# A pooling product in rounded parts and remainders, with its splits placed among the other work

## The diff under test

`zt` is split into a rounded part (ScalarE) and a remainder (VectorE), the averaging matrices are split once, in the last down projection of layer 0, and `mix` issues seven products of fp32r operands in place of three in float32. The first averaging matrix keeps a remainder; the other two are used rounded only. The root of layer 1's first norm stands ahead of the first weight copy of the stage, and VectorE does `mix_in` ahead of `keep_x`.

```diff
+        window_hi = hi[:, AHEAD, 0:GROUPS * 3 * P].rearrange("p (g t) -> p g t", g=GROUPS)
+        window_lo = lo[:, AHEAD, 0:GROUPS * P].rearrange("p (g t) -> p g t", g=GROUPS)
+        z_halves = [mid[:, 4 * n:4 * n + 4, :, :].rearrange("p k c t -> p (k c t)")
+                    .rearrange("p (c h d) -> p c h d", c=2, h=2) for n in range(2)]
...
# ScalarE, pooling stage
                     for g in range(GROUPS):
-                        prepare(S_POOL + g + AHEAD)
                         if g == 0:
                             row_root(N_MIX1)
+                        prepare(S_POOL + g + AHEAD)
+                        sc.wait_ge(job_emptied, J_POOL + g + 1)
+                        copy(z_halves[g % 2][:, 0], zt[g % 2]).then_inc(z_hi, 1)
+                        if g == 0:
                             take_x(T_POOL + 3, 3, V_MIX + DT)
# ScalarE, last down projection of layer 0
+                        if g.final and layer == 0 and m == 2 and i == 0:
+                            sc.wait_ge(windows_made, 2 * GROUPS)
+                            copy(window_hi, window).then_inc(window_split, 1)
# VectorE
+            def split_z(g):
+
+                ve.wait_ge(z_hi, g + 1)
+                Z = z_halves[g % 2]
+                V.tensor_tensor(Z[:, 1], zt[g % 2], Z[:, 0].bitcast(F32), ALU.subtract).then_inc(z_lo, 1)
...
                         if g > 0:
                             keep_z(g)
                             prepare(S_POOL + g + AHEAD)
+                            split_z(g)
+                            mix_in(g - 1)
                             if g > 1:
                                 keep_x(T_MIX + g - 2, g - 2, 1)
-                            mix_in(g - 1)
                         else:
...
                             keep_z(g)
                             prepare(S_POOL + g + AHEAD)
+                            split_z(g)
                             take_x(T_POOL + 3, 3, V_MIX + DT)
...
+                        if g.final and layer == 0 and m == 2 and i == 0:
+                            ve.wait_ge(window_split, 1)
+                            V.tensor_tensor(window_lo, window[:, :, 0:P], window_hi[:, :, 0:P].bitcast(F32),
+                                            ALU.subtract).then_inc(window_split, 1)
# TensorE
             def mix(g):
 
                 if g == 0:
-                    pe.wait_ge(windows_made, 2 * GROUPS)
-                pe.wait_ge(job_emptied, J_POOL + g + 1)
+                    pe.wait_ge(window_split, 2)
+                pe.wait_ge(z_lo, g + 1)
                 need(pe, x_mixed, g)
-                Z = zt[g % 2]
-                mm(aux[:, 0, :], window[:, g, 0:P], Z[:, 0, :], start=True, stop=True)
-                mm(aux[:, 1, :], window[:, g, 2 * P:], Z[:, 1, :], start=True, stop=False)
-                mm(aux[:, 1, :], window[:, g, P:2 * P], Z[:, 0, :], start=False, stop=True).then_inc(mix_done, 1)
+                Z = z_halves[g % 2]
+                mm(aux[:, 0, :], window_hi[:, g, 0:P], Z[:, 0, 0, :], start=True, stop=False)
+                mm(aux[:, 0, :], window_hi[:, g, 0:P], Z[:, 1, 0, :], start=False, stop=False)
+                mm(aux[:, 0, :], window_lo[:, g, :], Z[:, 0, 0, :], start=False, stop=True)
+                for c in range(2):
+                    mm(aux[:, 1, :], window_hi[:, g, 2 * P:], Z[:, c, 1, :], start=(c == 0), stop=False)
+                    ins = mm(aux[:, 1, :], window_hi[:, g, P:2 * P], Z[:, c, 0, :], start=False, stop=(c == 1))
+                ins.then_inc(mix_done, 1)
```

More of the change, by code:

```diff
@@ L424, in trunk @@
         mix_done = sem("mix_done")
+        window_split = sem("window_split")
+        z_hi = sem("z_hi")
+        z_lo = sem("z_lo")
         slot_used = sem("slot_used")
```

## The program it belongs to

```python
def multiscale_pool_mixer(h, w_groups, scale):      # windows 2, 4, 8, 16 over four groups of 512 channels
    ...
    for gi, w in enumerate(POOL_WINDOWS):
        lo = jnp.maximum(pos + 1 - w, 0)
        window_sum = prefix[:, 1:, gi] - prefix[:, lo, gi]
        count = jnp.minimum(pos + 1, w).astype(jnp.float32)
        outs.append(window_sum / count[None, :, None] - hg[:, :, gi])
    pooled = jnp.stack(outs, axis=2).astype(h.dtype)
    mixed = jnp.einsum('bsgc,gcd->bsgd', pooled, w_groups)
    return mixed.reshape(b, s, d) * scale

# layer 0: x += hybrid_ab_mixer(rms_norm(x)); x += swiglu(rms_norm(x))
# layer 1: x += multiscale_pool_mixer(rms_norm(x)); x += swiglu(rms_norm(x)); then a final rms_norm
# swiglu(h) = (silu(h @ w_gate) * (h @ w_up)) @ w_down, hidden width 5632
```

## Where the time went without the edit

| | |
|---|---|
| median of 3 runs | 1937.71 us (1937.54 to 1938.13) |
| profiled execution | 1938.14 us, its span 1936.4 us |
| PE busy | 1924.4 us, 99% |
| DVE busy | 1396.6 us, 72% |
| ACT busy | 925.2 us, 48% |
| POOL busy | 23.7 us, 1% |
| granted TensorE clock, mean | 0.998 |
| chain that ended last | PE 90%, DVE 8%, ACT 1% |

### Profiler output for the unedited kernel

One profiled execution on the slowest core, in us unless ns is written; L12 is line 12 of the kernel. 1 busy time (PEld: TensorE's weight loads), 2 busy tenths in 40 slices (PEclk: granted clock), 3 DMA queues, 4 the chain that ended last, 5 costly groups with the idle time before them and its releaser, 6 DMA issues.

```text
span 1936.4 us, 21975 instructions
## 1 busy us (share of the span) xinstructions
PE 1924.4 (99%) x9268; PEld 1611.4 (83%) x9268; DVE 1396.6 (72%) x1044; ACT 925.2 (48%) x723; POOL 23.7 (1%) x85
## 2 busy tenths in 40 slices
PE   9999999999999999999999999999999999999998
PEld 7889999988888888888888887788888888888886
DVE  6656788855757868878779556756877868968755
ACT  6444334436434545545445345633544544645443
POOL 1000000000000000000000030000000000000000
PEclk9999999999999999999999999999999999999999
DMA  9555444455555654747666655464575765746762
GB/s 307 178 177 165 153 152 152 149 178 164 183 196 190 244 196 174 276 139 251 242 207 227 223 183 167 137 209 152 205 273 175 254 203 194 260 133 238 260 210 94
DMA packets 214874, 380.92 MB, mean 197 GB/s; under 512 B 5937, under 2 KB 55170, under 8 KB 214530
## 3 DMA queue, kind: packets, MB, share of 16 engines
q1 hardware_dynamic: 214560, 379.10, 57.3%
q10 hardware_dynamic: 226, 0.55, 0.1%
HBM read 377.53 MB, written 2.10 MB: 196 GB/s over the span
## 4 chain that ended last, share of the span: by engine, by line
PE 90%; DVE 8%; ACT 1%; issue 0%; DMA 0%; SPq 0%; ACTq 0%
PE main L1595 39%; PE main L1601 19%; PE main L1537 8%; PE aux L1617 5%; PE main L1539 4%; DVE lo L990 4%; DVE raw L996 4%; PE aux L1621 3%; PE main L1617 2%; PE aux L1544 2%; PE main L1621 2%; PE aux L1706 1%; ACT hi L634 1%; PE main L1648 1%; PE main L1650 1%; PE main L1649 1%
## 5 line engine op out<-in xcount | busy, mean ns | idle before, releaser
L634 ACT CAST hi<-raw 128x2048 fp32r<-128x2048 f32 (+1 forms) x389 | 742.5, 1909 | 778.6 <-PE main L1601 492.9
L990 DVE TENSOR_TENSOR lo<-raw,hi 128x2048 fp32r<-128x2048 f32 x316 | 719.6, 2290 | 322.2 <-ACT hi L634 322.2
L1595 PE MATMUL main<-hi,act 128*128 128x512 f32 x1968 | 470.0, 391 | 0.0
L1595 PEld LDWEIGHTS main<-hi,act 128*128 128x128 f32 x1968 | 368.1, 188 | 77.5 <-issue 1.9
L1595 PE MATMUL main<-hi,mid 128*128 128x512 f32 x1616 | 385.6, 391 | 0.0
L1595 PEld LDWEIGHTS main<-hi,mid 128*128 128x128 f32 x1616 | 301.7, 188 | 63.0 <-DVE mid L1257 0.5
L1601 PE MATMUL main<-lo,act 128*128 128x512 f32 x984 | 243.1, 389 | 0.0
L1537 PE MATMUL main<-act,hi 128*128 128x512 f32 x640 | 229.1, 401 | 0.0
L981 DVE TENSOR_TENSOR lo<-raw,hi 128x2048 fp32r<-128x2048 f32 x71 | 162.6, 2290 | 80.0 <-ACT hi L634 80.0
L1601 PEld LDWEIGHTS main<-lo,act 128*128 128x128 f32 x984 | 184.7, 188 | 38.3
L1601 PE MATMUL main<-lo,mid 128*128 128x512 f32 x808 | 199.6, 389 | 0.0
(11 more groups left out here) (180 smaller groups left out, 1329.9 us busy)
## 6 DMA issues: line engine op xcount, KB each, us to landing
raw<-in_ffn_w_gate SPq DMA_DIRECT2D x104, 1024.0 KB, 5.3
raw<-in_ffn_w_up SPq DMA_DIRECT2D x88, 1024.0 KB, 6.4
raw<-in_ffn_w_down SPq DMA_DIRECT2D x88, 1024.0 KB, 5.0
raw<-in_ab_w_in SPq DMA_DIRECT2D x55, 1024.0 KB, 5.1
raw<-in_ab_w_out SPq DMA_DIRECT2D x16, 1024.0 KB, 5.0
raw<-in_pool_w SPq DMA_DIRECT2D x4, 1024.0 KB, 5.5
xn<-in_x SPq DMA_DIRECT2D x4, 512.0 KB, 8.3
raw<-in_ab_w_in SPq DMA_DIRECT2D x2, 512.0 KB, 6.5
```

The lines of the kernel that those rows point to most:

```text
L634: return nc.scalar.copy(out_, in_)
L990: V.tensor_tensor(lo[:, split_at(t), :], src, hi[:, split_at(t), :].bitcast(F32), ALU.subtract).then_inc(lo_ready, 1)
L1595: mm(o2[:, h, :], lhs[:, k0 + n, c, h * P:(h + 1) * P], w_hi, start=(first and c == 0 and n == 0), stop=False)
```

## On the chip

The edit hardly moved the run time (-0.14%).

The changed kernel took 1935.53 us (median of 22 runs, 1934.25 to 1937.03) against 1938.17 us before (22 runs, 1937.22 to 1939.74). The ratio is 0.9986, 95% interval 0.9979 to 0.9992: 2.64 us less, clear of zero, 0.14%.

A forecast was written before the change was run, and what follows sets the result against it. The prediction took TensorE to bound the kernel in the pooling stage. From 1937.7 us it subtracted 3.9 us for shorter averaging and added 1.3 us of waiting, giving 1935.1 us, 0.13% less, likely range 1933.8 to 1936.5 us.

The forecast's parts named there:

- TensorE bounds the stage, and what it does there is worth its full time until another chain becomes longer: Pooling stage: the chain of waits never leaves TensorE, so work removed there saves its full time until another engine's chain is longer.
- 2.58 us a group become 1.60 us, 3.9 us for four: Averaging of a channel group on TensorE: seven 0.23 us passes replace six of 0.43 us, saving 0.98 us a group.
- The splits under the down projection cost nothing: Down projection: a ScalarE copy and a VectorE subtraction, together some 2 us, fall where both engines wait for TensorE.
- The earlier root has the first split of Z ready in time: Start of the pooling stage: with the root moved earlier, the first split of Z is ready in time; no size given.
- A loop through squares, weight copy, remainder, split of Z and residual comes to about 7.9 us, so 1.3 us are given back: Pooling stage: VectorE and ScalarE's loop about equals TensorE's new 7.9 us period per group; waits give back 1.3 us.
- TensorE waits some tenths for turned columns, and the largest wait, 0.85 us, is at the end: After the last residual: 7.2 us of squares, weight copy, turned columns and remainder against 6.35 us of TensorE work.
- the small waits: TensorE's waits besides the largest one; with them the 0.85 us of waiting becomes 1.3 us.
- If the loop lengthens to some 9.5 us, the time ends near 1939 us: Strongest opposite case: split of Z and queueing lengthen the loop, each group costs more; slower by over 0.2% had chance 0.04.

## Looking back

### Why the prediction was right in the sum, and wrong in one place

The main cause of the outcome: in the mix six float32 passes of 0.43 us became seven fp32r passes of 0.23 us, on an engine that never waited in that stage. That takes 3.93 us off TensorE in four groups; some 1.1 us of it came back as waiting for a loop through ScalarE and VectorE. With the float32 products put back alone the kernel took 1938.19 us, level with the 1938.17 us before, where the changed kernel took 1935.53 us. The forecast was 1937.7 - 3.9 + 1.3 = 1935.1 us, that is 2.6 us less; measured were 2.64 us less.

The traces are compared over one stretch, from the start of the second pooling slice (TensorE's 24 passes on one slot of weights) to the start of the fifth feed-forward slice. A turn is the transposition of one group's new residual on TensorE, turned x its result, and a mix the product with the averaging matrix.

- **TensorE bounds the stage, and what it does there is worth its full time until another chain becomes longer.** Right, with its condition. The stretch takes 52.14 us in the trace before and 49.30 us in the one after, and in the changed kernel the chain of waits leaves TensorE from 1189.71 to 1211.81 us.
- **2.58 us a group become 1.60 us, 3.9 us for four.** Right: a mix took 1.62 us. With ScalarE's two squares a group moved behind the next group's work, the stretch was 48.30 us, 3.84 us below the kernel before, so nearly the whole saving is there to be had. The Trainium skill, FP8 and Floating Point Precision, section TensorE Precision Notes, says that true FP32 takes four passes through the array. The trace agrees in time: one float32 product of 512 columns takes 0.86 us in two rows of 0.43 us, 3.8 times the 0.227 us of an fp32r one (16 in 3.64 us).
- **The splits under the down projection cost nothing.** Right: they take 1.49 and 0.68 us, and the six slices around them take TensorE 34.46 us with them (1149.63 to 1184.09) as without (1149.03 to 1183.49). They ran too in the kernel with the float32 products back, which took 1938.19 us.
- **The earlier root has the first split of Z ready in time.** Right, and worth more than the sentence let on. With the root alone put back behind the weight copy TensorE stood 2.4 us for the remainder of Z, the stretch was 52.29 us and the time 1938.62 us: all of the gain was gone. Early, the table load of 1.28 us ran while ScalarE had nothing else to do: even after load and root it waited 0.55 us before its next weight copy. The Trainium skill, ScalarE: Activation LUTs, section What ACT_TABLE_LOAD costs, gives about 1283 ns for the load itself; the 1.28 us of this trace agrees.
- **A loop through squares, weight copy, remainder, split of Z and residual comes to about 7.9 us, so 1.3 us are given back.** The loop was right: its lap is 7.9 us in the changed kernel, and with only four passes in each mix, 2.8 us less for TensorE, it was 7.91 us and the stretch 49.09 us, just 0.21 us shorter. The amount was 1.1 us, not 1.3. The lap is no longer than TensorE's period of 7.94 us, so the loss comes once, from the lag with which the loop starts, and not group by group.
- **TensorE waits some tenths for turned columns, and the largest wait, 0.85 us, is at the end.** This step failed. The wait for turned columns, at the second turn, was 0.98 us. The one at the end, at the fourth feed-forward slice, was 0.25 us for its weight loads and cost 0.13 us. The second turn needs the residual and also the remainder of the turned x before it, and VectorE now does that one last. The forecast let the last turn start as soon as the last residual is done; in the changed kernel the residual was done at 1226.88 us and the turn started at 1227.73, as TensorE had already waited at the second turn. When the turn was made to wait for ScalarE's copy instead of VectorE's remainder, the second turn started at once, the last one 0.06 us behind the residual, 0.7 us of waiting showed up at the fourth slice, and the stretch shrank by only 0.19 us. So the two waits are one lag, which shows at the one place or at the other. The sum held for that reason, and in part by luck: the 0.45 us added for the small waits had no row behind it.
- **If the loop lengthens to some 9.5 us, the time ends near 1939 us.** It didn't lengthen in the changed kernel. The price was about right: with VectorE's remainder of turned x alone put back ahead of the residual a lap took 9.19 us and the kernel 1938.13 us.

What the forecast didn't price at all is the order of residual and turned x. With turned x put first the lap grew because the residual then waits for ScalarE's copies of turned x, and the stretch was 51.65 us. So the root and the order are worth nothing under float32 products, and 3.0 and 2.4 us once the passes are shorter.

### What to carry to other kernels

When work is taken off the engine that bounds a stage, add up each lap of the other engines' in-order lists from one release to the next: that lap is the new floor (here 7.9 us, where TensorE's period was 8.9 us before), and work that nobody waits for, such as two squares of 1.4 us for a later norm, belongs behind what the next lap needs. A lap just as long as the new period loses nothing by itself, but it keeps the lag that it starts with. A wait that the trace shows at one instruction may only be where the floor happens to show; before removing it, ask whether the lap gets shorter. Parts of a change that save nothing alone can decide whether the part that saves does so.

### What the runs showed of the hardware

The 1.28 us table load ahead of the root began at 1187.64 us, while the row sum that the root waits for was made only from 1188.49 to 1188.64 us; the root ran at 1188.94 us, right behind the load. The load did not wait for the operand of the instruction that needs it, so moving the root ahead of the weight copy hid the load as well. Not every load ran ahead in this way: the one at 1241.90 us, ahead of the next sigmoid, came after 2.50 us of idle time that VectorE ended. In the kernels with seven fp32r passes each of these went at 0.23 us, no slower than in a long slice (16 in 3.64 us).
